# A decoder block with product-key experts: 352 tokens dense and 160 fetched instead of 384 and 128, and a second selection among 112 sums

## The chip, the cores and the metric

The kernel runs on one core of a Trainium2 chip. The metric is device time in microseconds (us) of one execution. Five engines work side by side, each on its own list of instructions in order, and wait for one another through semaphores: TensorE (PE in the profile, with its weight loads as PEld), VectorE (DVE), ScalarE (ACT), GpSimd (POOL) and SyncE (SP, which here only issues transfers). Sixteen DMA engines move data between the memory of the chip and that of the core.

## The reference

The input x has 512 tokens of 1024 numbers. After two token mixers, which the change does not touch, comes an expert layer; this is what matters here:

```python
q = (h @ w_q).reshape(bsz, s, PK_HEADS, PK_DIM)          # 8 heads, 256
s1 = jnp.einsum('bshd,hnd->bshn', q[..., :PK_HALF], kf[:, 0])   # 128 keys
s2 = jnp.einsum('bshd,hnd->bshn', q[..., PK_HALF:], kf[:, 1])
v1, i1 = lax.top_k(s1, PK_TOPK)                            # 16 of 128
v2, i2 = lax.top_k(s2, PK_TOPK)
cand = (v1[..., :, None] + v2[..., None, :]).reshape(bsz, s, PK_HEADS, PK_TOPK * PK_TOPK)
best, c = lax.top_k(cand, PK_TOPK)                         # 16 of 256 sums
e1 = jnp.take_along_axis(i1, c // PK_TOPK, axis=-1)
e2 = jnp.take_along_axis(i2, c % PK_TOPK, axis=-1)
expert = e1 * N_KEYS + e2                                  # of 128 x 128
gate = jax.nn.softmax(best, axis=-1)
...
u_sel = jnp.take(u_tab, et, axis=0)
act = jax.nn.gelu(jnp.einsum('tkd,td->tk', u_sel, xt), approximate=False)
v_sel = jnp.take(v_tab, et, axis=0)
return jnp.einsum('tk,tkd->td', gt * act, v_sel)
```

So every token picks 8 x 16 = 128 of 16384 experts; an expert is one row of u_tab and one of v_tab, 1024 numbers each. The token's output is the sum over its experts of gate times gelu(u . h) times v. A residual and a last norm follow.

## The kernel before

The expert layer is computed in two ways at once. The first 384 tokens (three tiles of 128, DT = 3, TD = 384) are dense: PE computes the scores of all 16384 experts for them, the gates of experts that a token has not picked are zero, and PE multiplies with all of v. The last 128 tokens are fetched: for each of their 128 picks, GpSimd gathers one row of u_tab per token (one token per partition), DVE takes the dot product with the token (`dot`), and later the row of v_tab is gathered and added with its weight (`add_row`).

Numbers in float32r are split in a high and a low half (uH, uL and so on); a product is three matmuls. A score block (`scores`) is 128 experts by all dense tokens: 24 matmuls with 128 columns of weights and 384 moving columns. A unit (`unit`) is 128 experts for the values: for each of three tiles 6 matmuls, with the tile's weights (aH, aL) as stationary and 512 columns of v moving. Four blocks make a group (G = 4); there are 32 groups.

In time the layer has three stages. First the search: DVE selects 16 of 128 for both halves of the keys, forms the 256 sums of a head (`cand`), selects 16 of them by MAX8, FIND_INDEX8 and MATCH_REPLACE8 twice, and picks the expert numbers by comparing with one-hot rows; meanwhile PE works off 40 score blocks ahead (PRE_T = 40), whose gelu is stored to memory (g_dram). POOL makes the low halves of u there. PE's last block of the 40 has transposes inside it which need the result of the search (`across`, semaphore ee_picked). Then the weights stage: 24 score blocks, and between their quarters small matmuls of one-hot rows (oh2, rh, made by DVE and POOL) which lay the gates of 384 tokens out by expert; ACT copies them out (wst) and SyncE stores them (w_dram). Then the loop over the groups: per group PE does four units and two score blocks of the next group, DVE weighs the gelu by the gates (`weigh`), makes the low halves (`a_low`, `v_low`, `u_low`), and between them handles the fetched rows; ACT makes the high halves and the gelu.

DVE's order is written by hand in `step(i, par, more)`: an even group (par = 0) has the dots of 8 rows, an odd one the additions of the same 8 picks. The rows lie in a ring of 8 buffers (SR = 8); POOL fetches the next row into a buffer when `row_used` says that it is free. SyncE loads, per group, four v blocks (`load_v`, one buffer for each, freed by vL), two u blocks for the group after the next, and the gates and stored gelu (`load_wg`). All transfers of SyncE stand in one queue, the gathers of POOL in another. At the end ACT and DVE norm the fetched tile first and then the three dense ones as PE ends them (`tile_done`).

## Time and profile before

| | us |
|---|---|
| timed runs, median of 3 | 1708.78 |
| lowest and highest | 1708.63 and 1710.92 |
| span of the profiled execution, first to last instruction | 1706.8 |
| PE busy | 1694.1 |
| DVE busy | 1393.3 |
| ACT busy | 742.8 |
| POOL busy | 675.9 |

For the profiled execution the page gives its span and no other time; the median of the timed runs is 2.0 us longer. The page has engines' busy time, the span in slices, the chain that ended last, and groups of instructions. In a group of PE, `unit<-h2H,uH 128*128 128x384` reads: weights of 128 rows by 128 columns, 384 moving columns. Matmuls overlap in time, so their lengths add up to more than the span; what one costs is seen from start to start.

### The profile page before, as it was taken

Reading aid. Unit: us, or ns where it says so; the run is one execution under the profiler, and the core shown is the slowest. Engines: PE = TensorE matmul, PEld = TensorE weight load, DVE = VectorE, ACT = ScalarE, POOL = GpSimd, SP = SyncE. Lnnn points to the kernel's source line nnn. Section 1 sums busy time; section 2 is a strip of 40 time slices with the busy share of each in tenths; the row PEclk is TensorE's granted clock in tenths of the full one; section 3 lists DMA queues with packets and bytes.
Section 4 is the critical chain, followed back from the end, with each engine's and each line's share of the span. In section 5 each row is a group of like instructions: output and inputs, shape, how many; then the busy total and the mean of one; then the engine's idle time right before and its main releaser. Section 6 shows DMA issues by size and latency. Waiting matters only on the chain.

```text
span 1706.8 us, 33761 instructions
## 1 busy us (share of the span) xinstructions
PE 1694.1 (99%) x12005; PEld 1498.7 (88%) x12005; DVE 1393.3 (82%) x2763; ACT 742.8 (44%) x1059; POOL 675.9 (40%) x555
## 2 busy tenths in 40 slices
PE   9999999999999999999999999999999999999998
PEld 6878888788888999999998888888888888888887
DVE  5379989565788999999996988887778888777886
ACT  5555445543423333477773433333333333333333
POOL 0000000010253666688873554443435444344440
PEclk9999999999999999999999999999999999999999
DMA  5221132253321555566669999999999999999982
GB/s 186 86 75 40 55 96 77 83 204 123 112 84 70 175 175 170 188 240 231 242 228 358 391 394 392 325 335 345 342 374 343 342 333 338 336 352 354 352 310 98
DMA packets 158288, 399.07 MB, mean 234 GB/s; under 512 B 12512, under 2 KB 78176, under 8 KB 156416
## 3 DMA queue, kind: packets, MB, share of 16 engines
q1 hardware_dynamic: 118496, 252.20, 42.2%
q0 software_dynamic: 39712, 145.77, 22.8%
q8 instruction: 54, 0.88, 0.2%
q14 instruction: 26, 0.21, 0.0%
HBM read 353.75 MB, written 44.04 MB: 233 GB/s over the span
## 4 chain that ended last, share of the span: by engine, by line
PE 84%; DVE 11%; DMA 2%; ACT 1%; issue 1%; SPq 1%; DVEq 0%; ACTq 0%
PE unit L425 84%; DVE oneh L2124 1%; DMA vraw<-v_tab 1%; DVE oneh L2114 1%; DVE ci L2100 1%; DVE ci L2095 1%; DVE oneh L2118 1%; DVE best L2098 1%; DVE cscr L2096 1%; DVE best L2093 1%; DVE cand L2089 1%; DMA g_dram<-ge 0%; SPq L1083 0%; DMA xin<-xT 0%; DVE accs L2201 0%
## 5 line engine op out<-in xcount | busy, mean ns | idle before, releaser
L425 PE MATMUL unit<-h2H,uH 128*128 128x384 f32 x1024 | 349.1, 341 | 0.2 <-ACTq L1493 0.2
L425 PE MATMUL unit<-h2L,uH 128*128 128x384 f32 x1024 | 343.8, 336 | 0.0
L2327 POOL DMA_INDIRECT ring<-u_tab,idx x128 | 204.1, 1594 | 221.1 <-DVE accs L2201 194.8
L425 PE MATMUL unit<-vH,aH 128*128 128x512 f32 x768 | 237.9, 391 | 0.7 <-DVE aL L2176 0.5
L425 PE MATMUL unit<-vH,aL 128*128 128x512 f32 x768 | 237.3, 390 | 0.0
L425 PE MATMUL unit<-vL,aH 128*128 128x512 f32 x768 | 237.2, 390 | 0.0
L2327 POOL DMA_INDIRECT ring<-v_tab,idx x128 | 149.8, 1171 | 198.5 <-DVE ring L2187 188.5
L425 PE MATMUL unit<-h2H,uL 128*128 128x384 f32 x1024 | 204.0, 336 | 0.0
L1167 ACT ACTIVATE ge<-unit 128x384 f32<-128x384 f32 x128 | 62.4, 487 | 321.2 <-PE unit L425 321.2
L425 PEld LDWEIGHTS unit<-h2H,uH 128*128 128x128 f32 x1024 | 192.5, 188 | 2.8 <-issue 0.4
L425 PEld LDWEIGHTS unit<-h2L,uH 128*128 128x128 f32 x1024 | 192.6, 188 | 2.4
L425 PEld LDWEIGHTS unit<-h2H,uL 128*128 128x128 f32 x1024 | 178.3, 188 | 0.0
L2182 DVE TENSOR_TENSOR vL<-vraw,vH 128x1024 fp32r<-128x1024 f32 x128 | 156.1, 1220 | 21.4 <-ACT vH L1167 21.4
L425 PEld LDWEIGHTS unit<-vL,aH 128*128 128x128 f32 x768 | 144.2, 188 | 31.1
L425 PEld LDWEIGHTS unit<-vH,aL 128*128 128x128 f32 x768 | 144.1, 188 | 30.7
L1167 ACT ACTIVATE vH<-vraw 128x1024 fp32r<-128x1024 f32 x128 | 134.9, 1055 | 82.8 <-PE unit L425 58.5
L2201 DVE SCALAR_TENSOR_TENSOR accs<-ring,spa,accs 128x1024 f32<-128x1024 f32 x128 | 164.0, 1281 | 4.7 <-DVE spa L2192 3.3
L425 PEld LDWEIGHTS unit<-vH,aH 128*128 128x128 f32 x768 | 143.1, 188 | 27.4 <-issue 1.0
L2347 POOL TENSOR_SCALAR oh<-cst,e2s 128x128 f32<-128x128 f32 x192 | 146.3, 775 | 29.5 <-PE unit L425 27.8
L2187 DVE SCALAR_TENSOR_TENSOR ring<-ring,h2T 128x1024 f32<-128x1024 f32 x128 | 155.8, 1217 | 0.0
L1167 ACT ACTIVATE aH<-af 128x384 fp32r<-128x384 f32 x128 | 66.7, 521 | 200.2 <-DVE af L2171 164.6
L2275 POOL DMA_DIRECT2D gate_dram<-gst x16 | 8.9, 555 | 330.0 <-ACT gst L1167 330.0
(313 smaller groups left out, 3192.8 us busy)
## 6 DMA issues: line engine op xcount, KB each, us to landing
uraw<-uT SPq DMA_DIRECT2D x128, 512.0 KB, 7.3
vraw<-v_tab SPq DMA_DIRECT2D x128, 512.0 KB, 8.6
wraw<-wall SPq DMA_DIRECT2D x68, 512.0 KB, 3.7
w_dram<-wst SPq DMA_DIRECT2D x12, 2048.0 KB, 6.7
wg<-w_dram SPq DMA_DIRECT2D x31, 768.0 KB, 9.5
g_dram<-ge SPq DMA_DIRECT2D x64, 192.0 KB, 1.9
gl<-g_dram SPq DMA_DIRECT2D x32, 384.0 KB, 10.9
gate_dram<-gst POOLq DMA_DIRECT2D x16, 256.0 KB, 2.3
```

The costliest lines, as they stand in the source:

```text
L425: return pe.matmul(out, lhsT, rhs, start=start, stop=stop, skip_group_check=True)
L1167: return act.activation(out, in_, f, **kw)
L2089: tick(tt(cand[:, :, :, :], bc2(tv[:, t, 0], TOPK), bc1(tv[:, t, 1], TOPK), ALU.add))
L2093: tick(dve.max(best[:, t, hd, 0:8], cd))
L2095: tick(dve.max_index(ci[:, t, hd, 0:8], best[:, t, hd, 0:8], cd))
L2096: tick(dve.match_replace(cscr[:, hd % 2, :], best[:, t, hd, 0:8], cd, -3.0e38))
L2098: tick(dve.max(best[:, t, hd, 8:16], cscr[:, hd % 2, :]))
L2182: tt(vL[:, g, :], vraw[:, g, :], vH[:, g, :], ALU.subtract).then_inc(vl_dve, 1)
L2187: stt(ring[k][:, :], ring[k][:, :], 1.0, h2T[:, :], ALU.mult, ALU.mult, accum_out=spd[:, k:k + 1]).then_inc(row_used, 1)
L2201: stt(accs[:, :], ring[k][:, :], spa[:, k:k + 1], accs[:, :], ALU.mult, ALU.add).then_inc(row_used, 1)
L2327: pool.indirect_dma_start(out=ring[k][:, :], out_offset=None, in_=(u_tab, v_tab)[half], in_offset=bass.IndirectOffsetOnAxis(ap=idx[:, SR * ...
L2347: ins = pool.tensor_scalar(oh2[:, b, k, :], C(C_IOTA), e2s[:, tok:tok + 1], None, ALU.is_equal)
```

## The change

Dense are now the first 352 tokens (TN = 352), fetched the last 160. The additional 32 tokens (XN = 32, tokens 352 to 383) are laid on the 128 partitions as four strips of 32: each strip has the same 32 tokens and a quarter of their 128 picks, so that 32 more rows per partition are gathered in all. The ring has 10 buffers: in each round of two groups 8 rows are of the 128 tokens (SM) and 2 of the 32 (SX).

```diff
 PKH, TOPK, NK = 8, 16, 128
+TOP_I, LOW_J = 4, 4
+NTOP = TOP_I * TOPK
+NCAND = NTOP + (TOPK - TOP_I) * LOW_J
...
+TN = 352
+NB = TN // T_W
+XN = TD - TN
+XS = P // XN
...
-SR = 8
-RING = (169, 173, 191, 195, 199, 203, 149, 153)
+SM, SX = 8, 2
+SR = SM + SX
+RING = (169, 173, 191, 195, 199, 203, 149.5, 153.5, 141.5, 145.5)
...
-    cand = at("cand", 125, [P, PKH, TOPK, TOPK])
+    cand = at("cand", 125, [P, PKH, NCAND])
...
-    ge = at("ge", 183, [P, 2, TD])
-    aH = at("aH", 125, [P, G, TD], F32R)
+    ge = at("ge", 183, [P, 2, TN])
+    aH = at("aH", 125, [P, G, TN], F32R)
...
+    h2X = at("h2X", 93, [P, DC, T])[:, :, TD:]
+    accX = at("accX", 109, [P, DC, T])[:, :, TD:]
```

On PE the 32 tokens are laid out four times by matmuls (`hx`), the score blocks have 352 moving columns, the third tile has 96 columns of weights, and behind its last matmul a matmul with a 0/1 matrix (`fold`) adds the four strips' sums (accX) into its last 32 rows.

```diff
             pe.wait_ge(h_new, 2 * DC)
             for k in range(2):
+                o = begin(f"hx{k}", 5 - k)
+                for c in range(DC // 2):
+                    for q in range(XS):
+                        last = mm(o[strip(q), c * P:(c + 1) * P], h2f[:, 4 * k + c, TN:TD], C(C_ID))
+                last.then_inc(fill_sem(f"hx{k}"), 1)
...
-                    last = mm(bank[4 + s][:, 0:TD], u[:, s, c, :], x[:, c, 0:TD], k == 0, k == 3 * DC - 1)
+                    last = mm(bank[4 + s][:, 0:TN], u[:, s, c, :], x[:, c, 0:TN], k == 0, k == 3 * DC - 1)
...
                 for t in range(DT):
+                    toks = dense(t)
                     for l, r in ((aH, vH), (aH, vL), (aL, vH)):
                         for k in range(2):
-                            last = mm(acc[t][:, k, :], l[:, g, tile(t)], r[:, g, k * 512:(k + 1) * 512], False, final)
+                            last = mm(acc[t][0:toks.stop - toks.start, k, :], l[:, g, toks],
+                                      r[:, g, k * 512:(k + 1) * 512], False, final)
+                    if final and t == DT - 1:
+                        pe.wait_ge(row_used, P // SM * 2 * SR)
+                        for k in range(2):
+                            last = mm(acc[t][P - XN:, k, :], fold[:, :], accX[:, 4 * k:4 * k + 4, :], False, True)
```

SyncE loads 11 instead of 12 blocks of gates, and after the search moves the picks and gates of the 32 tokens into the strips.

```diff
-                sp.dma_start(wg[:, par], w_dram[:, :, bass.ds(q * G, G), :].rearrange("b p e t -> p b e t")
+                sp.dma_start(wg[:, par], w_dram[0:NB, :, bass.ds(q * G, G), :].rearrange("b p e t -> p b e t")
...
+            sp.wait_ge(idx_ready, 2)
+            rest = slice(P - XN, P)
+            gates = best[:, DT - 1].rearrange("p a b -> p (a b)")
+            for q in range(XS):
+                sp.dma_start(idxx[strip(q), :], idxt[rest, strip(q)]).then_inc(x_moved, 16)
+                sp.dma_start(gtx[strip(q), :], gates[rest, strip(q)]).then_inc(x_moved, 16)
+            sp.dma_start(fold[:, :], folds).then_inc(x_moved, 16)
```

ACT copies the strips into h2X, in the space that the shorter h2H leaves free; its own copies and POOL's subtraction for h2 now cover 352 columns.

```diff
+            for k in range(2):
+                wait_filled(act, f"hx{k}")
+                fn(h2X[:, 4 * k:4 * k + 4, :], ps(f"hx{k}").rearrange("p (c n) -> p c n", n=P), ACT.Copy).then_inc(
+                    take_sem(f"hx{k}"), 1)
```

In the search a sum v1[a] + v2[b] can be among the first 16 only if (a + 1)(b + 1) is at most 16 with both in falling order. Kept are all 16 partners of the first 4 and the first 4 partners of the other 12: 64 + 48 = 112. The position among the 112 is turned back into a and b by four more steps.

```diff
+            tick(dve.memset(accX[:, :, :], 0.0))
...
-                tick(tt(cand[:, :, :, :], bc2(tv[:, t, 0], TOPK), bc1(tv[:, t, 1], TOPK), ALU.add))
+                tick(tt(cand[:, :, 0:NTOP].rearrange("p h (a b) -> p h a b", b=TOPK),
+                        bc2(tv[:, t, 0, :, 0:TOP_I], TOPK), bc1(tv[:, t, 1], TOP_I), ALU.add))
+                tick(tt(cand[:, :, NTOP:].rearrange("p h (a b) -> p h a b", b=LOW_J),
+                        bc2(tv[:, t, 0, :, TOP_I:], LOW_J), bc1(tv[:, t, 1, :, 0:LOW_J], TOPK - TOP_I), ALU.add))
...
-                tick(tsc(c1[:, 0, :], cflat, 4, None, ALU.logical_shift_right))
-                tick(tsc(c1[:, 1, :], cflat, TOPK - 1, None, ALU.bitwise_and))
+                tick(tsc(cpart[:, 0, :], cflat, 4, None, ALU.logical_shift_right))
+                tick(tsc(cpart[:, 1, :], cflat, 2, None, ALU.logical_shift_right))
+                after()
+                skipped = NTOP // LOW_J - TOP_I
+                tick(stt(c1[:, 0, :], cpart[:, 1, :], float(-skipped), cpart[:, 0, :], ALU.add, ALU.max))
+                after()
+                tick(stt(cdown[:, 0, :], c1[:, 0, :], float(-TOPK), cflat, ALU.mult, ALU.add))
+                tick(stt(cdown[:, 1, :], c1[:, 0, :], float(-LOW_J), cflat, ALU.mult, ALU.add))
+                after()
+                tick(stt(c1[:, 1, :], cdown[:, 1, :], float(-LOW_J * skipped), cdown[:, 0, :], ALU.add, ALU.max))
...
-            stt(idx[:, :], ee[:, DT, 0, :], float(NK), ee[:, DT, 1, :], ALU.mult, ALU.add).then_inc(idx_ready, 1)
+            for t, dst in ((DT, idx), (DT - 1, idxt)):
+                stt(dst[:, :], ee[:, t, 0, :], float(NK), ee[:, t, 1, :], ALU.mult, ALU.add).then_inc(idx_ready, 1)
```

In the loop the rows 8 and 9 of the ring take their own token and total. The gates' product becomes two (8 and 2 columns). `step` has ten rows at new places.

```diff
-                stt(ring[k][:, :], ring[k][:, :], 1.0, h2T[:, :], ALU.mult, ALU.mult,
-                    accum_out=spd[:, k:k + 1]).then_inc(row_used, 1)
+                row, x = (ring[k][:, :], h2T[:, :]) if k < SM else (by_chunk_of_d(ring[k]), h2X)
+                stt(row, row, 1.0, x, ALU.mult, ALU.mult, accum_out=spd[:, k:k + 1]).then_inc(row_used, 1)
...
-                stt(accs[:, :], ring[k][:, :], spa[:, k:k + 1], accs[:, :], ALU.mult, ALU.add).then_inc(row_used, 1)
+                row, total = (ring[k][:, :], accs[:, :]) if k < SM else (by_chunk_of_d(ring[k]), accX)
+                stt(total, row, spa[:, k:k + 1], total, ALU.mult, ALU.add).then_inc(row_used, 1)
```

```diff
+                rows, m = (idx, SM * i + k) if k < SM else (idxx, SX * i + k - SM)
                 pool.indirect_dma_start(
                     out=ring[k][:, :], out_offset=None, in_=(u_tab, v_tab)[half],
-                    in_offset=bass.IndirectOffsetOnAxis(ap=idx[:, SR * i + k:SR * i + k + 1], axis=0)
+                    in_offset=bass.IndirectOffsetOnAxis(ap=rows[:, m:m + 1], axis=0)
                 ).then_inc(row_loaded[k], 16)
```

The order on DVE in an even group of the loop, from the third weighing to the next group's first (the two lists show the unrolled last round; af, aL, vL, uL are the steps `weigh`, `a_low`, `v_low`, `u_low`; a ring row with spd is a dot). Before:

```order
L2171 TENSOR_TENSOR af<-ge,wg 128x384
L2187 SCALAR_TENSOR_TENSOR ring_190,spd<-ring_190,h2T 128x1024
L2176 TENSOR_TENSOR aL<-af,aH 128x384
L2138 TENSOR_TENSOR uL<-uraw,uH 128x1024
L2187 SCALAR_TENSOR_TENSOR ring_191,spd<-ring_191,h2T 128x1024
L2182 TENSOR_TENSOR vL<-vraw,vH 128x1024
L2187 SCALAR_TENSOR_TENSOR ring_192,spd<-ring_192,h2T 128x1024
L2171 TENSOR_TENSOR af<-ge,wg 128x384
L2187 SCALAR_TENSOR_TENSOR ring_193,spd<-ring_193,h2T 128x1024
L2176 TENSOR_TENSOR aL<-af,aH 128x384
L2138 TENSOR_TENSOR uL<-uraw,uH 128x1024
L2182 TENSOR_TENSOR vL<-vraw,vH 128x1024
```

And now, on DVE at the same place, where ring_203 and ring_204 are the two new buffers:

```order
L2252 SCALAR_TENSOR_TENSOR ring_199,spd<-ring_199,h2T 128x1024
L2199 TENSOR_TENSOR uL<-uraw,uH 128x1024
L2252 SCALAR_TENSOR_TENSOR ring_200,spd<-ring_200,h2T 128x1024
L2243 TENSOR_TENSOR vL<-vraw,vH 128x1024
L2252 SCALAR_TENSOR_TENSOR ring_201,spd<-ring_201,h2T 128x1024
L2232 TENSOR_TENSOR af<-ge,wg 128x352
L2252 SCALAR_TENSOR_TENSOR ring_202,spd<-ring_202,h2T 128x1024
L2237 TENSOR_TENSOR aL<-af,aH 128x352
L2199 TENSOR_TENSOR uL<-uraw,uH 128x1024
L2252 SCALAR_TENSOR_TENSOR ring_203,spd<-ring_203,h2X 128x1024
L2243 TENSOR_TENSOR vL<-vraw,vH 128x1024
L2252 SCALAR_TENSOR_TENSOR ring_204,spd<-ring_204,h2X 128x1024
```

The group's last vL had seven dots ahead of it and now has nine; one dot stands behind it as before.

On PE between the keys' matmuls and the first score block (cst,h2f and cst,x are transposes of the fetched tile). Before:

```order
L425 MATMUL unit<-keys,qt 128x128 x8
L425 MATMUL unit<-cst,rs_152 128x1 x4
L940 MATMUL unit<-cst,h2f 128x128 x8
L945 MATMUL unit<-cst,x_72 128x128 x8
L966 UNCONDITIONAL_BRANCH
L966 ISA
L425 MATMUL unit<-h2H,uH 128x384
```

And now:

```order
L450 MATMUL unit<-keys,qt 128x128 x8
L450 MATMUL unit<-cst,rs_152 128x1 x4
L450 MATMUL unit<-cst,h2f 32x128 x32
L971 MATMUL unit<-cst,h2f 128x128 x8
L976 MATMUL unit<-cst,x_72 128x128 x8
L997 UNCONDITIONAL_BRANCH
L997 ISA
L450 MATMUL unit<-h2H,uH 128x352
```

The 32 matmuls of the strips stand ahead of the transposes, and all score blocks come behind them.

## Rows read from the trace of the kernel before

**Rows 1.** The page: busy time of each engine, share of the span, instructions.
```profile
PE 1694.1 (99%) x12005; PEld 1498.7 (88%) x12005; DVE 1393.3 (82%) x2763; ACT 742.8 (44%) x1059; POOL 675.9 (40%) x555
```
**Rows 2.** Stretches: length, then PE, PEld, DVE, ACT, POOL busy; clock, DMA share, GB/s.
```profile
548.10:716.80 168.70, 167.53 (x969) 167.16 (x969) 162.91 (x372) 64.34 (x91) 108.25 (x43) 1.00 0.51 167
716.80:903.70 186.90, 186.32 (x1347) 185.56 (x1345) 173.42 (x597) 137.71 (x145) 148.54 (x197) 1.00 0.66 239
940.00:965.00 25.00, 24.84 (x121) 21.60 (x120) 24.43 (x30) 10.09 (x16) 17.20 (x10) 1.00 1.06 382
965.00:990.00 25.00, 25.00 (x124) 22.11 (x123) 24.17 (x34) 10.24 (x15) 11.73 (x11) 1.00 1.04 395
1114.80:1164.30 49.50, 49.50 (x241) 43.73 (x240) 40.64 (x53) 17.72 (x26) 23.15 (x16) 1.00 0.95 346
```
**Rows 3.** Timeline of PE: start us, length us, what, count; wait in brackets.
```profile
22.35 0.39 PE L425 MATMUL unit<-hH,wloH 128*96 128x512 f32 x1
22.57 0.40 PE L425 MATMUL unit<-hH,wloL 128*96 128x512 f32 x1
22.81 0.63 PE L425 MATMUL unit<-hL,wloH 128*64 128x512 f32 x2
...
541.44 1.98 PE L425 MATMUL unit<-xgH,wL 128*128 128x512 f32 x8
543.26 2.02 PE L425 MATMUL unit<-keys,qt 128*128 128x128 f32 x16
...
550.93 1.55 PE L425 MATMUL unit<-h2H,uL 128*128 128x384 f32 x8
552.32 0.33 PE L425 MATMUL unit<-h2H,uH 128*128 128x384 f32 x1
```
**Rows 4.** Timeline of PE: starts of units (0,0), (0,3), (1,3), (30,3).
```profile
915.38 0.72 PE L425 MATMUL unit<-vH,aH 128*128 128x512 f32 x2 [0.54 <-DVE aL L2176]
...
932.27 0.62 PE L425 MATMUL unit<-vH,aH 128*128 128x512 f32 x2
...
957.37 0.70 PE L425 MATMUL unit<-vH,aH 128*128 128x512 f32 x2 [0.16 <-DVE vL L2182]
...
1675.89 0.61 PE L425 MATMUL unit<-vH,aH 128*128 128x512 f32 x2
```
**Rows 5.** Timeline of PE: weights of 64 columns, in pairs for two column halves.
```profile
279.76 0.66 PE L425 MATMUL unit<-cst,gdev 128*64 128x128 f32 x8
```
**Rows 6.** Groups of the page's kind, PE: float32 matmuls of 512 columns; count, busy, mean.
```profile
L425 PE MATMUL unit<-v_in,cst 128*128 128x512 f32 x8 | 4.5, 639 | 0.0
```
**Rows 7.** Waits from 548.1 to 716.8: engine, line, for whom: us, times, longest.
```profile
PE unit L974 <- DVE ee L2127: 1.2, 1, 1.2
```
**Rows 8.** Groups of DVE: the second selection and the sums; last, the first selection.
```profile
L2098 DVE MAX8 best<-cscr 128x8 f32<-128x256 f32 x32 | 13.7, 428 | 1.1
L2089 DVE TENSOR_TENSOR cand<-tv 128x2048 f32<-128x2048 f32 x4 | 11.2, 2795 | 0.3
...
L2062 DVE MAX8 tv<-scr 128x8 f32<-128x128 f32 x64 | 14.0, 281 | 0.6
```
**Rows 9.** Groups of DVE, the fetched rows: additions and dots.
```profile
L2201 DVE SCALAR_TENSOR_TENSOR accs<-ring,spa,accs 128x1024 f32<-128x1024 f32 x128 | 164.0, 1281 | 4.7 <-DVE spa L2192 3.3
...
L2187 DVE SCALAR_TENSOR_TENSOR ring<-ring,h2T 128x1024 f32<-128x1024 f32 x128 | 155.8, 1217 | 0.0
```
**Rows 10.** Waits from 716.8 to 903.7, of DVE.
```profile
DVE uL L2138 <- ACT uH L1167: 9.1, 19, 0.6
```
**Rows 11.** Transfers: line, engine, count, KB each, us from issue to landing.
```profile
wg<-w_dram SPq DMA_DIRECT2D x31, 768.0 KB, 9.5
...
gl<-g_dram SPq DMA_DIRECT2D x32, 384.0 KB, 10.9
```
**Rows 12.** Timelines of DVE and ACT at the loop's start.
```profile
930.53 1.22 DVE L2182 TENSOR_TENSOR vL<-vraw,vH 128x1024 fp32r<-128x1024 f32 x1
...
936.09 1.06 ACT L1167 ACTIVATE vH<-vraw 128x1024 fp32r<-128x1024 f32 x1 [6.71 <-DMA vraw<-v_tab]
```

More of the change, by code:

```diff
@@ L223, in build @@
     idx = at("idx", 9, [P, P], U32)
+    idxt = at("idxt", 9.5, [P, P], U32)
+    idxx = at("idxx", 10, [P, XN], U32)
+    gtx = at("gtx", 10.125, [P, XN])
+    fold = at("fold", 10.25, [P, XN])
+    h2X = at("h2X", 93, [P, DC, T])[:, :, TD:]
+    accX = at("accX", 109, [P, DC, T])[:, :, TD:]
     ring = [at(f"ring{k}", o, [P, D]) for k, o in enumerate(RING)]
```

61 lines of the change are left out of this document (39 added, 22 removed).

## The prediction

> **What bounds the kernel now.** I read the page first: TensorE (PE) is busy 99% of the span [rows 1]. A busy PE is not yet a bound, so I went to the stretches, and then to the order of time inside each. From 548 us on there are three stages, all with PE at 99% or more, at the full granted clock (1.00) [rows 2]: the search (548 to 717), where PE works off 40 score blocks while VectorE (DVE) does the second selection; the building of the weights (717 to 904), with 24 score blocks; and the loop of 32 groups (904 to 1700). DVE is at 97%, 93% and 82% in them.
>
> What one matmul costs is its pitch, start to start, since durations overlap. Eight of 384 columns start at 550.93 and the next block at 552.32: 0.174 us each. Eight of 512 columns go from 541.44 to 543.26: 0.2275 us each [rows 3]. The difference, 0.054 us for 128 columns, is 0.42 ns per column, so the moving columns set the pitch. Weights of 128 columns are no floor here: 16 matmuls of 128 columns take 2.02 us, at most 0.13 us each [rows 3]. So PE's work, not a wait, bounds all three stages, and what the change takes from PE counts until another engine is late.
>
> **The change part by part.** Scores. Each of the 128 blocks has 24 matmuls and loses 32 columns in each: 32 x 0.42 ns = 13.4 ns, 0.32 us a block. 40 blocks in the search are 12.8 us, 24 beside the weights 7.7 us, 62 in the loop 19.8 us. The two blocks between 904 and 915 give nothing: there PE waited 0.54 us for aL [rows 4], whose chain begins at a transfer and not at PE.
>
> Values. The third tile's weights shrink to 96 columns, but its matmuls still stream 512: same count, same pitch. Where the kernel has 96-column weights with 512 moving columns, the starts are 0.22 and 0.24 us apart (22.35, 22.57, 22.81) [rows 3] against 0.2275, so I take 0. The Trainium skill (TensorE: Matmul & The Clock Gate, "The mechanism" and "LDWEIGHTS (loading the stationary operand)") says that a weight load overlaps a running matmul only in another row group and lasts columns / 1.2 GHz; by that the 768 matmuls of this tile would each lose 27 ns, 20 us in all, and the kernel would take 1656. The trace speaks against it: at most 0.13 us holds a load and a matmul of 128 columns, which one after the other would be 107 + 53 ns by the page.
>
> New PE work ahead of the search: 32 matmuls for hx, two records each as for the keys (8 in the program, 16 in the trace [rows 3]), so 64. The nearest row has strips of 64 columns in pairs, 8 in 0.66 us [rows 5], at most 0.083 us each. At that price it is 5.3 us; if four strips overlap where there two do, half, 2.6; without any overlap 64 x 0.13 = 8.3 [rows 3]. The strips lie in different columns as in that row, and its 0.66 holds the last one's whole length, so I take 1.8. ACT's two copies run beside the transposes that follow. At the end the fold is 2 matmuls of 512 columns, 4 records at 4.5/8 = 0.56 us [rows 6]: 2.2 us, fully exposed, since it stands behind the last matmul and ahead of the last tile's norm.
>
> Search on DVE. PE waited 1.2 us for its end [rows 7], so the two were level, and PE alone could not have become faster. A MAX8 over 256 sums takes 428 ns, one over 128 takes 281 [rows 8], so at 112 about 263; I take 150 ns off each of the five steps of the 32 heads, 24 us. The sums themselves shrink from 2048 to 896 per tile: 11.2 us [rows 8] becomes 4.9. New are four small index steps a tile, a second index product and a memset of 1024: 17 x 0.3 (a 128-wide step like MAX8, 0.28 [rows 8]) + 1.3 (an addition of 1024 [rows 9]) = 6.4 us. Net 24 us against the 12.8 that PE saves: the cover holds with about 10 us, and PE's wait of 1.2 goes too. If the search did not shrink, PE would wait and this stage would give nothing. SyncE's nine small transfers wait for idxt; behind them stand only the u loads beside the weights, which come after PE's 40 blocks anyway. Stage: -14.0.
>
> Weights stage. The weights are still built for 384 tokens; only PE's scores shrink. DVE is busy 173.4 of 186.9 us [rows 2] and waited 9.1 us for uH [rows 10], an ACT copy that stands behind a copy out of PE's bank. PE's new need is 179.2. If DVE's waits stayed whole, 173.4 + 9.1 = 182.5 would rule (-4.4); as they follow PE they should shrink. I take -7.4.
>
> Loop. From unit (1,3) at 957.37 to (30,3) at 1675.89 there are 29 groups: 24.78 us each [rows 4]. PE's new need is 24.78 - 2 x 0.32 = 24.13. DVE is busy 40.6 us in two groups [rows 2]; it gets two dots (1.22) and two additions (1.28) [rows 9], 5.0 us, and 0.2 for a second gate; 16 steps of 384 columns lose about 0.05 each, 0.7. That is 45.1 us in 48.3: 93%, not the bound. Transfers per group: 2 u, 4 v and 8 fetched rows of 512 KB, wg 768 KB, gl 384 KB [rows 11], 8.52 MB or 344 GB/s, as the window says (346) [rows 2]. Now 10 rows, wg 704, gl 352 KB: 9.47 MB. At 395 GB/s, which the engines moved at share 1.04 in 965 to 990 [rows 2], that takes 23.98 us: just under PE's 24.13. This is the tightest point of the change.
>
> Loop start. In the first two groups DVE has no lead: unit (0,3) started at 932.27, its vL (930.53 + 1.22) was there 0.5 us before, and unit (1,3) waited 0.16 for vL [rows 4, 12]. Two more rows now stand ahead of that vL in DVE's order: 2.3 us, and PE arrives earlier. That costs about 1.9 us in the first group. In the second the row work partly hides behind the v transfer (ACT waited 6.7 us for vraw [rows 12]), and 1.5 us more remain: 3.4, less 0.7 that PE waited before. I take +3 (2 to 6). After that DVE gains at most 24.13 - 22.6 = 1.5 us a group, but transfers only 0.15, so the lead stays small and a late row is felt; for that I take +2 over the loop, from 0 to 12 (0.4 us a group).
>
> **Sum.** 1.8 - 14.0 - 7.4 - 19.8 + 3 + 2 + 2.2 = -32.2 us. The span of the profiled execution is 1706.8; the timed runs' median is 1708.8, 2.0 us more, which I leave as it is. So 1676.6.
>
> **The rivals.** First, the transfers set the pace of the loop but do not slow it. At 382 GB/s, the lowest of the full stretches (940 to 965) [rows 2], a group takes 24.8 us, as now; the loop gives nothing, and 1708.8 + 1.8 - 14.0 - 7.4 + 2.2 + 3 = 1694.4. For it: the margin is 0.15 us in 24. Against: in the full stretch that follows PE was busy 25.00 of 25 us [rows 2].
>
> Second, slower: fetched rows crowd out v and u. If the 346 GB/s of the steady loop were what the engines can give and not what is asked, a group took 27.4 us, 32 x 2.6 = 83 more: 1708.8 - 17.4 + 83 = 1774. It ends slower from 25.3 us a group on, 374 GB/s. Against it: 395 was moved for 25 us at a time. The Trainium skill (DMA: Bandwidth & Descriptors, "Specifications") gives about 358 GB/s as the HBM limit of a core; by that a group would take 26.5 us and the kernel 1745. The trace exceeds it, with 395.
>
> Third, the change does not shorten PE: were 0.174 us a floor of the weight load, nothing in the three stages would fall, and hx, fold and loop start less the 1.2 us wait would leave 1708.8 + 1.8 + 2.2 + 3 - 1.2 = 1714.6. Against: the 0.13 us above.
>
> Fourth, the 96-column weights do shorten the values: were the 0.22 the true pitch, 768 x 7.5 ns = 5.8 us less, 1670.8. Against: the 0.24 beside it.
>
> **How the numbers follow.** Forecast 0.77; first rival 0.11, of which 0.02 ends within 0.2%; second 0.06; third 0.04; fourth 0.02. A measurement of this kernel tells about 0.2% (3.4 us) from no change. Faster: 0.77 + 0.09 + 0.02 = 0.88; same 0.02; slower 0.06 + 0.04 = 0.10. Range: the low end takes loop start at 2, the steady loss at 0, two hidden blocks in full and the 0.3 of the weights stage, 1673, less 3 for the rounding of the pitches: 1670. The high end takes in the first rival with hx at the 2.6 and a little of its 5.3: 1696. Left out are the second and third rival and the edges of the others, together under 0.2.
>
> **What would show it.** Score matmuls of 352 columns at 0.160 us; value matmuls of 96 at 0.227; no PE wait for DVE at the end of the search, which ends about 12 us sooner; the weights stage about 7 us shorter with DVE near 97%; the loop at 24.1 us a group with transfers at about 390 GB/s and DVE at 93%; two short PE waits for vL in the first groups; 2 us of fold. Wrong would be a period over 24.5 us with ACT waiting for vraw or DVE for rings, or PE waiting for rh in the weights stage.

## The result, and the profile after

The changed kernel takes 1698.0 us (median of the timed runs, 1696.0 to 1699.0) against 1709.5 for the kernel before in the same session: a ratio of 0.9932, 95% interval 0.9920 to 0.9943. Forecast were 1676.6 us, in a range of 1670 to 1696. PE's shorter score matmuls came out nearly as forecast; two thirds of the forecast gain of 32.2 us did not arrive. The two profiled executions (spans 1706.8 and 1696.2) put the difference into stretches. In seven kernels with the same search as the changed one that stage took 160.4 to 163.6 us, so a single execution tells it to 2 us or so.

| stretch | before, us | after, us | difference | forecast |
|---|---|---|---|---|
| up to the first score block (hx lies here) | 548.1 | 552.3 | +4.2 | +1.8 |
| search, up to the first weight batch | 169.5 | 161.7 | -7.8 | -14.0 |
| weights, up to unit (0,0) | 197.8 | 189.6 | -8.2 | -7.4 |
| loop of 32 groups | 785.1 | 784.9 | -0.2 | -14.8 |
| after the last unit (fold lies here) | 6.3 | 7.6 | +1.3 | +2.2 |

The page of the changed kernel, where [rows 1] stood before, shows more work on VectorE (DVE) and GpSimd (POOL), and PE at 99% as before:

```profile
PE 1673.5 (99%) x12073; PEld 1445.5 (85%) x12073; DVE 1453.1 (86%) x2897; ACT 733.9 (43%) x1061; POOL 783.5 (46%) x619
```

The stretches of the changed kernel, with the columns of [rows 2]: search, weights, the first 24.4 us of the loop, the next 24, and two groups of the steady loop.

```profile
552.30:714.00 161.70, 157.63 (x970) 156.62 (x970) 155.30 (x382) 64.19 (x93) 110.98 (x44) 0.99 0.52 170
714.00:903.60 189.60, 189.29 (x1416) 188.70 (x1416) 176.10 (x599) 138.19 (x148) 151.74 (x202) 1.00 0.70 252
903.60:928.00 24.40, 22.50 (x106) 18.18 (x107) 20.19 (x32) 6.00 (x9) 18.05 (x13) 1.00 1.03 392
928.00:952.00 24.00, 20.59 (x94) 16.77 (x92) 18.82 (x22) 9.42 (x14) 10.19 (x8) 0.93 1.04 394
...
1114.80:1163.60 48.80, 48.80 (x242) 41.24 (x241) 45.36 (x62) 17.24 (x25) 29.63 (x21) 1.00 1.04 397
```

PE is short by 4.1 us in the search, hardly in the weights stage, and by 5.3 us in the 48 us at the loop's start. In the steady loop it never waits, DVE is at 93% and the transfers run at 397 GB/s, all as forecast. But the 48.8 us are two groups: one takes 24.40 us, not 24.13.

**The steady loop.** PE's timeline in it: the start of a score block, its last eight matmuls, and the unit that follows (its three tiles).

```profile
1143.48 0.32 PE L450 MATMUL unit<-h2H,uH 128*128 128x352 f32 x1
...
1146.05 1.45 PE L450 MATMUL unit<-h2H,uL 128*128 128x352 f32 x8
1147.34 0.62 PE L450 MATMUL unit<-vH,aH 128*128 128x512 f32 x2
...
1148.73 0.62 PE L450 MATMUL unit<-vH,aH 128*128 128x512 f32 x2
...
1150.12 0.62 PE L450 MATMUL unit<-vH,aH 128*96 128x512 f32 x2
...
1151.50 0.63 PE L450 MATMUL unit<-vH,aH 128*128 128x512 f32 x2
```

The 24 score matmuls take 3.86 us, 0.161 each: the forecast's 0.160. But the 18 value matmuls take 4.16 us, 0.231 each, where [rows 3] had 0.2275, and those of the two unchanged tiles lose as much as those with 96 columns. From 1100 to 1600 us the mean pitch is 232.1 ns with 128 columns (983 matmuls) and 230.6 with 96 (492); before it was 227.8. For the 72 value matmuls of a group that is 0.27 us.

**The loop's start.** The first groups took 25.16, 25.20 and then 24.77 us before; they take 30.31, 30.44 and then 24.40 now. Beyond its own steady pace the start costs 12.0 us, against 0.8 before. PE's three waits there, and two of the lines behind the second:

```profile
922.26 0.69 PE L450 MATMUL unit<-vH,aH 128*128 128x512 f32 x2 [1.85 <-DVE vL L2243]
...
933.95 0.73 PE L450 MATMUL unit<-vH,aH 128*128 128x512 f32 x2 [3.41 <-DVE aL L2237]
...
935.71 1.05 PE L450 MATMUL unit<-vH,aH 128*128 128x512 f32 x2
936.57 1.05 PE L450 MATMUL unit<-vL,aH 128*128 128x512 f32 x2
...
954.71 0.70 PE L450 MATMUL unit<-vH,aH 128*128 128x512 f32 x2 [2.35 <-DVE vL L2243]
```

Behind the second wait, of 3.4 us, PE runs at its lower clock, 1.2 GHz (the granted clock is 0.50 from 936 to 938): 935.71 to 936.57 is 0.86 us for two matmuls, 0.43 each. The same comes behind the third wait (0.50 from 956 to 958). Fourteen such matmuls in the first two groups cost 2.8 us beside the 7.6 of the waits. The second wait is a chain that begins at a transfer, as ACT's timeline shows:

```profile
931.08 1.06 ACT L1211 ACTIVATE vH<-vraw 128x1024 fp32r<-128x1024 f32 x1 [12.47 <-DMA vraw<-v_tab]
```

**The end of the search.** PE's waits there, where [rows 7] had 1.2 us, are longer, not gone:

```profile
PE unit L1005 <- DVE best L2130: 3.0, 1, 3.0
PE unit L450 <- DVE oh L2217: 0.7, 1, 0.7
PE unit L1005 <- DVE ee L2187: 0.4, 1, 0.4
```

### The profile page after: what moved, and what is told of

The parts are those of the page before. It is cut to its first block, busy times and chain, and to the rows that moved or that the text cites. A ratio compares the mean times of both kernels' runs of the same rounds, so it can differ in the third digit from the quotient of the medians.

```text
span 1696.2 us, 34154 instructions
## 1 busy us (share of the span) xinstructions
PE 1673.5 (99%) x12073; PEld 1445.5 (85%) x12073; DVE 1453.1 (86%) x2897; ACT 733.9 (43%) x1061; POOL 783.5 (46%) x619
## 4 chain that ended last, share of the span: by engine, by line
PE 85%; DVE 11%; DMA 2%; ACT 1%; issue 1%; SPq 1%; DVEq 0%; ACTq 0%
PE unit L450 84%; DVE oneh L2184 2%; DMA vraw<-v_tab 1%; DVE oneh L2178 1%; DVE ci L2152 1%; DVE ci L2147 1%; DVE cand L2140 1%; DVE oneh L2174 1%; DVE best L2150 1%; DVE cw L2171 1%; DVE cscr L2148 0%; DVE c L2161 0%; DVE accs L2267 0%; DVE best L2145 0%; DMA g_dram<-ge 0%
## 5 line engine op out<-in xcount | busy, mean ns | idle before, releaser
L450 PE MATMUL unit<-h2H,uH 128*128 128x352 f32 x1024 | 335.3, 329 | 0.2 <-ACTq L1541 0.2
L450 PE MATMUL unit<-h2L,uH 128*128 128x352 f32 x1024 | 330.1, 324 | 0.0
L450 PE MATMUL unit<-vH,aH 128*128 128x512 f32 (+1 forms) x768 | 240.9, 395 | 7.8 <-DVE vL L2243 4.2
L450 PE MATMUL unit<-vL,aH 128*128 128x512 f32 (+1 forms) x768 | 242.6, 397 | 0.0
L450 PE MATMUL unit<-vH,aL 128*128 128x512 f32 (+1 forms) x768 | 240.4, 394 | 0.0
L450 PEld LDWEIGHTS unit<-h2H,uH 128*128 128x128 f32 x1024 | 193.0, 188 | 4.6 <-issue 0.4
L450 PEld LDWEIGHTS unit<-h2L,uH 128*128 128x128 f32 x1024 | 194.2, 190 | 2.8
L450 PE MATMUL unit<-h2H,uL 128*128 128x352 f32 x1024 | 192.0, 325 | 0.0
L1211 ACT ACTIVATE aH<-af 128x352 fp32r<-128x352 f32 x128 | 63.6, 497 | 279.2 <-DVE af L2232 277.2
L450 PEld LDWEIGHTS unit<-vH,aL 128*128 128x128 f32 (+1 forms) x768 | 138.5, 180 | 41.6
L450 PEld LDWEIGHTS unit<-vH,aH 128*128 128x128 f32 (+1 forms) x768 | 136.4, 180 | 42.2 <-issue 6.1
L450 PEld LDWEIGHTS unit<-vL,aH 128*128 128x128 f32 (+1 forms) x768 | 138.2, 180 | 40.1
L450 PEld LDWEIGHTS unit<-h2H,uL 128*128 128x128 f32 x1024 | 167.9, 188 | 0.0
```

The costliest lines, as they stand in the source:

```text
L450: return pe.matmul(out, lhsT, rhs, start=start, stop=stop, skip_group_check=True)
L1211: return act.activation(out, in_, f, **kw)
```

## The experiments: the pitch of the value matmuls

Two theories: weights of 96 columns slow the matmuls around them (A), or the two added rows per group slow PE through their traffic (B). The first kernel makes all weights 128 columns wide again by zeros, and leaves the rest of the change alone.

```
-    af = at("af", 3, [P, 2, TN])            (aH and aL likewise)
+    af = at("af", 3, [P, 2, TD])
+            tick(dve.memset(af[:, :, TN:TD], 0.0))
-                    toks = dense(t)
+                    toks = tile(t)
```

> The changed kernel, with the third tile's weights widened back to 128 columns: columns 352 to 383 of af are zeroed once and split with the rest, so every matmul of the sum over V has weights of 128 columns again, while the scores stay at 352 tokens and the ten fetched rows per group stay. In the changed kernel the value matmuls come 0.230 to 0.235 us apart (0.227 before) and a group takes 24.40 us where 24.13 was forecast. Theory A, a switch between weights of 96 and 128 columns slows the matmuls behind it: they fall back to 0.227 us, a group takes 24.1 us, and the time is some 8 us under the changed kernel's 1698, near 1690. Theory B, the matmuls are slowed by the traffic of the ten rows (memory and engines more crowded): the pitch and the 24.40 us stay, and the time stays at 1697 to 1699. The search and the first two groups of the loop should not move under either.

Measured: 1687.4 us, ratio 0.9871 (0.9854 to 0.9887), 10.6 us under the changed kernel. One unit, and the start of the next, in the steady loop:

```profile
1144.29 0.62 PE L450 MATMUL unit<-vH,aH 128*128 128x512 f32 x2
...
1148.37 0.62 PE L450 MATMUL unit<-vH,aH 128*128 128x512 f32 x2
```

4.08 us for 18 matmuls, 0.227 each; a group takes 24.05 us. The transfers still run at 393 GB/s and the first two groups still take 30.7 and 30.5 us. Theory A holds, B falls.

The next kernel leaves the two rows out and keeps the 96 columns.

```
-SM, SX = 8, 2
+SM, SX = 8, 0
```

> The changed kernel with 352 dense tokens, in which the 32 other tokens of the third tile are left out: their two rows per group are neither fetched nor multiplied nor added, so eight rows per group as before. Theory A (switch of weight width): a group still takes 24.40 us in the steady loop. Theory B (traffic of the two added rows): the value matmuls come 0.227 us apart again and a group takes 24.13 us, some 8 us less over the loop. On the first two groups, which took 30.3 us each instead of 24.4: if the transfers queued at the loop's start are what delays vraw, four gathers fewer in that stretch bring them back to about 25.2 us each as before the change, 10 us less, so 1688 by A and 1680 by B; if they stay near 30 us, the cause is not the added rows. If neither helps, 1698.

Measured: 1690.8 us, ratio 0.9893 (0.9877 to 0.9910). The steady group stays at 24.40 us to the hundredth, though the transfers fall to 349 GB/s: B falls a second time. (The gain lies at the loop's start, below.) Then the 96 columns alone, in the kernel before:

```
+                            n = P if t < DT - 1 else 96
-    last = mm(acc[t][:, k, :], l[:, g, tile(t)], ...)
+    last = mm(acc[t][0:n, k, :], l[:, g, t * P:t * P + n], ...)
```

> The kernel before, in which the third tile's weights in the sum over V are 96 columns wide instead of 128: 32 tokens of that tile are left out of the sum, and nothing else is changed (384 tokens in the scores, eight rows per group). Theory A (switch of weight width): a group goes from 24.77 to about 25.04 us, so the time goes up by about 8 us, to 1717 or 1718. Theory B (traffic): no change, 24.77 us and 1709.5 within 1.5. A third possibility, which was a rival of the prediction: matmuls with 96 columns are quicker, by 6 us and more in all.

Measured: 1715.0 us, ratio 1.0030 (1.0018 to 1.0041). A group goes from 24.77 to 24.93 us, with value matmuls at 230 ns (128 columns) and 231 (96). So less work in the array made this kernel slower by 5.5 us. Is it the switch between the widths? Every second unit went through the tiles backwards, which halves the switches:

```
-                for t in range(DT):
+                for t in range(DT) if final or g % 2 == 0 else reversed(range(DT)):
```

> The changed kernel, in which every second unit of the sum over V goes through the three tiles backwards (the last unit excepted), so that a group has 4 switches between weights of 96 and 128 columns instead of 8; its widths, instructions and bytes stay. A group takes 24.40 us in the changed kernel and 24.05 with all weights 128 columns wide. Theory A1, each switch costs a share: half of the 0.35 us stays, a group takes 24.2 to 24.25 us, and the time falls by 4 to 6 us, to 1692 to 1694. Theory A2, a loop with both widths in it is slow throughout, whatever the order: 24.40 us and 1698.

Measured: 1698.9 us, ratio 0.9932 (0.9918 to 0.9945), a group 24.41 us. The price per switch (A1) falls. In before96 the 128-column matmuls do fall back to 227 ns; what they lose lies in the nine or so behind each 96-column tile, which repeat the stretch behind a score block (233, 236, 224, 231, 236, 228, 232, 231 ns). In reverse the same stretch runs through the second of two adjoining tiles of 96 columns, so a change of width is not what it takes. One width of 96 columns everywhere, and then 64 beside 128, were the last two of this series (the edit of before96 with other numbers):

> The kernel before with weights of 96 columns in all three tiles of the sum over V (32 tokens of each of the three tiles are left out of it). With 128 columns everywhere a group takes 24.77 us, with 96 in the third tile alone 24.93 us and every value matmul, of 96 and of 128 columns, 230 to 231 ns. If 96 columns are slow in themselves: 230 to 231 ns for all of them and 24.93 us per group. If only the mixture of the two widths is slow: 227 to 228 ns and 24.77 us per group, time 1709 within 3.

> The kernel before with weights of 64 columns in the third tile of the sum over V (64 tokens of it are left out), 128 in the other two. If any mixture of widths is slow: about 24.93 us per group, as with 96 columns. If it hangs on 96 columns, which is no half of 128: 24.77 us, as with 128 everywhere.

Single runs of 1714.9 and 1711.6 us, against 1709.1 for the kernel before beside them; the traces tell more. all96 takes 24.95 us per group, its value matmuls 230 ns each. One unit of it, 4.14 us long:

```profile
1144.14 0.62 PE L425 MATMUL unit<-vH,aH 128*96 128x512 f32 x2
...
1148.28 0.62 PE L425 MATMUL unit<-vH,aH 128*96 128x512 f32 x2
```

before64 takes 24.85 us, with 230 ns at 64 columns and 228 at 128. So narrow weights are slow in themselves, without any mixture: by 2 ns a matmul against the mean of 228 in the kernel before, by 3 against the 227 at which its 128-column matmuls settle. Beside 96 columns the 128-column matmuls lose 2 ns on the mean in a loop with scores of 384 columns (230.0 against 227.9) and 5 in one with 352 (232.1 against the padded kernel's 226.8), and beside 64 columns hardly any (228.3). Why the engine does that is open; what it costs is not.

## The experiments: the loop's start

In norow the first two groups took 25.54 and 26.44 us. Four gathers fewer (two rows, their u and their v) gave back 8.8 of the 11.1 us that the start had got longer, with no matmul at the lower clock (in the profiled execution, which is 2.7 us under the median of the four). So the rows are the cause, but in two ways at once: norow also takes their dots out of DVE's order, and of PE's waits the one behind the late v transfer (3.4 us) goes, while the waits for vL fall from 4.2 to 2.4 us only. How the gathers act shows in the queues of the changed kernel's first 24 us (904 to 928) and of the kernel before (915 to 939). q0 carries the gathers, q1 SyncE's loads; packets, MB, share of 16 engines.

```profile
q0 software_dynamic: 1828, 6.65, 70.8%
q1 hardware_dynamic: 2145, 2.74, 32.0%
```

```profile
q0 software_dynamic: 1582, 5.76, 60.8%
q1 hardware_dynamic: 2524, 3.71, 42.8%
```

Both move 9.4 to 9.5 MB with the engines full (the shares add up to 103 and 104%): what the gathers gain, the loads of v, u, wg and gl lose. The Trainium skill (DMA: Bandwidth & Descriptors, "Queues, rings and completion order") says that an engine takes packets from its queues in turn; the changed kernel's counts are near that (1828 and 2145 packets, where a gather's holds 3.6 KB and a load's 1.3 KB on the mean), those of the kernel before are not (1582 and 2524), so it is not shown here that this is what shares out the bytes. SyncE is held up as well, as its timeline in the changed kernel shows: an issue of gl takes 15 us, where one took 10.6 in the kernel before, and the vraw request behind it goes out at 933. The vraw that ACT waits for until 931 is not that one: it had gone out at 911, with the two that follow it, and was 20 us on its way, against 15 for the same one before.

```profile
911.19 4.87 SPq L1114 DMA_DIRECT2D vraw<-v_tab  x3
...
917.88 15.35 SPq L1120 DMA_DIRECT2D gl<-g_dram  x1
933.49 0.36 SPq L1114 DMA_DIRECT2D vraw<-v_tab  x1
```

Is it the order of the requests (C) or the bytes (D)? On the kernel with padded weights I changed the order of the requests, and moved ACT's wait for the stored gelus behind the first vH; no bytes change:

```
-            for s in range(2):
-                act.wait_ge(g_stored[s], 16 * NPRE // 2)
             def step(i, par, more):
...
+                for s in range(2):
+                    act.wait_ge(g_stored[s], 16 * NPRE // 2)
                 own_gelu(q, 0)
...
+            for g in range(2):
+                wait_low(sp, 0, g)
+                load_v(1, g)
             load_wg(1, 1)
```

> The kernel with 128-column weights padded with zeros (1687.4), in which only the start of the loop is put in another order: ScalarE waits for the stored gelus only before its first own gelu and not before the first vH, and SyncE asks for the vraw rows of groups 1's first two units as soon as vL frees them, ahead of the wg, gl and uraw loads. In the kernel it starts from, the first two groups take 30.7 and 30.5 us instead of 24.05, TensorE's waits there are 2.5 (vL of unit 3), 4.1 (aL behind a late vraw) and 2.8 us (vL of unit 3), and 15 matmuls behind the waits run at twice the pitch. Theory C, the order of the requests decides (vraw was asked for late, at 911, behind blocked requests): the wait for vraw goes with the slow matmuls behind it, 4 to 8 us less, 1680 to 1683. Theory D, the bytes decide (14 MB asked for in the first group against 9.5 in a later one, so some 11 us more at 400 GB/s whatever the order): the waits only move to the rows or to another group, and the time stays within 2 us of 1687.4.

Measured: 1684.6 us, ratio 0.9845 (0.9827 to 0.9863), 2.8 us less. The first group is down to 24.73 us, but the second takes 27.72 and the fourth 28.49: most of the wait moved. Then fewer bytes at the start: vL and three ring buffers change places, so that five rows and not two are fetched during the weights stage.

```
-RING = (169.5, 173.5, 191, 195, 199, 203, ...)     vL at 76
+RING = (169.5, 173.5, 80.5, 84.5, 88.5, 76, ...)   vL at 191
-            for n in range(2):
+            for n in range(5):
                 hots(n)
                 fetch(n)
...
+            dve.wait_ge(acc_begun, 1)                (DVE, ahead of the loop)
```

> The kernel with 128-column weights padded with zeros (1687.4), in which five rows instead of two are fetched during the stage of the weights: three ring buffers change places with vL, into memory that is free there. 1.5 MB less are asked for at the loop's start. Theory D (bytes decide): 3.7 us of transfers less at 400 GB/s, 3 to 6 us less time with the matmuls at twice the pitch, 1682 to 1684. Theory C (order decides): GpSimd also reaches the last rows some 3.7 us earlier, so their gathers are still ahead of vraw; 0 to 2 us less. If three more fetches on GpSimd delay its one-hot rows in the weights stage, up to 3 us are added there.

Measured: 1683.7 us, ratio 0.9850 (0.9832 to 0.9867), 3.7 us less, which is 1.5 MB at 400 GB/s. The weights stage got no longer (189.1 us). Both edits together:

> Both edits of the loop's start at once, on the kernel with padded weights: five rows fetched in the weights stage, and the vraw rows of group 1 asked for first. Alone they gave 3.7 and 2.8 us. If bytes decide: the gain of the order is not added to that of the earlier rows, since the transfers run at 394 to 400 GB/s through the first groups in both; 1682 to 1684. If the order decides as well: the gains add up, 1680 to 1681.

Measured: 1682.7 us, ratio 0.9836 (0.9823 to 0.9849): 4.7 us, less than the 6.5 of the sum. Neither theory stands alone. For firstv D had allowed 2 us at most and C had asked for 4 to 8; for early C had allowed 2 and D had asked for 3 to 6. By medians early gives 0.9 us more than firstv, by means 0.4 less (one of firstv's four runs took 1680.3), so which part is larger is not told. The two together fell where D had put them (1682 to 1684) and not at the full sum (1680 to 1681): the two gains overlap. My reading, argued and not shown by a run of its own, is that the loop opens with a debt of bytes. At 397 GB/s asked for in the steady loop there is next to nothing to pay it from, and PE stands still until it is paid.

## The experiments: the end of the search

By the groups of DVE, the selections did fall by the forecast 24 us (75.0 to 51.0; the MAX8 of [rows 8] that took 428 ns takes 278 now). Yet from its copy into iow, ahead of the first sums, to the last ee DVE's chain went from 158.3 to 151.6 us only. The rest went up by 17.6 us where I had set it at nothing. Four of the groups that took it, in the changed kernel's search:

```profile
L2140 DVE TENSOR_TENSOR cand<-tv 128x384 f32<-128x384 f32 x4 | 11.0, 2752 | 0.0
...
L2171 DVE CAST cw<-c 128x128 uint16<-128x128 uint32 x8 | 8.4, 1097 | 0.1
...
L2161 DVE SCALAR_TENSOR_TENSOR c<-cpart 128x128 uint32<-128x128 uint32 x4 | 7.8, 1942 | 0.1
...
L2138 DVE TENSOR_TENSOR cand<-tv 128x512 f32<-128x512 f32 x4 | 2.8, 690 | 0.3
```

An addition of 384 elements takes four times what one of 512 takes; in the kernel of the next test it takes 954 ns. The timelines of POOL and DVE in the first tile show what happens:

```profile
573.40 2.42 POOL L2389 TENSOR_TENSOR uL<-uraw,uH 128x1024 fp32r<-128x1024 f32 x1 [1.41 <-ACT uH L1211]
577.27 2.48 POOL L2389 TENSOR_TENSOR uL<-uraw,uH 128x1024 fp32r<-128x1024 f32 x1 [1.45 <-ACT uH L1211]
```

```profile
573.53 2.43 DVE L2161 SCALAR_TENSOR_TENSOR c<-cpart 128x128 uint32<-128x128 uint32 x1
576.00 0.29 DVE L2163 SCALAR_TENSOR_TENSOR cdown<-c,ci 128x128 f32<-128x128 uint32 x1
...
577.22 2.67 DVE L2171 CAST cw<-c 128x128 uint16<-128x128 uint32 x2
```

The operation that begins just after POOL's subtraction ends 0.14 us after it (575.96 and 575.82), and its neighbours of the same size take 0.29. The Trainium skill (SBUF — State Buffer, "Who interferes with whom") says that DVE and GpSimd share a pair of ports as an exclusive lock; the trace agrees, with these 2.43 us beside 0.29. The test is to cut POOL's instruction into four:

```
+                for c in range(0, DC, 2):
-                pool.tensor_tensor(uL[:, slot % 2, :, :], ...)
+                    last = pool.tensor_tensor(uL[:, slot % 2, c:c + 2, :], ...)
```

> The changed kernel, in which GpSimd makes uL of the search stage in four pieces of two chunks (some 0.6 to 0.7 us each) instead of one of 2.4 us. In the changed kernel short VectorE operations of the search that need 0.26 to 0.43 us took 2.4 to 2.6 us when they began beside that subtraction, and ended 0.1 to 0.3 us after it. Theory A, such an operation waits for GpSimd's whole operation: they shrink to under 1 us, VectorE's chain from the second selection to ee gets 8 to 15 us shorter, TensorE's waits at the end of the search (about 6 us with the matmuls behind them) shrink to 1 or 2, and the time falls by about 4 us to 1694. Rival, the two engines only share a rate, so that the same overlap costs the same however it is cut: VectorE's sum of busy time stays within 3 us, and the time stays at 1698, or rises by the added starts on GpSimd if uL then comes late.

Measured: 1705.0 us, ratio 0.9977 (0.9967 to 0.9986), 7 us over the changed kernel. The first half of theory A holds: c<-cpart takes 293 ns on the mean where it took 1942, cw 497 (1097), the oneh product 2713 (4382), and DVE's work outside the selections falls from 104.7 to 75.4 us. The second half does not follow, as the waits of the search show (PE's and DVE's):

```profile
PE unit L450 <- POOL uL L2390: 9.5, 5, 2.6
```

```profile
DVE gsum L2126 <- ACT best L1211: 35.6, 1, 35.6
```

Now POOL is the one that loses its turn: four pieces with what lies between them take 3.6 us and more, and PE waits for uL. And DVE's lead ends in a wait for ACT's exponentials, which stand in ACT's order behind 36 blocks.

How much is the smaller selection worth here? First the changed kernel with the old one:

```
-    cand = at("cand", 125, [P, PKH, NCAND])                (two additions fill it, six index operations follow)
+    cand = at("cand", 125, [P, PKH, TOPK, TOPK])
+                tick(tt(cand[:, :, :, :], bc2(tv[:, t, 0], TOPK), bc1(tv[:, t, 1], TOPK), ALU.add))
+                tick(tsc(c1[:, 0, :], cflat, 4, None, ALU.logical_shift_right))
+                tick(tsc(c1[:, 1, :], cflat, TOPK - 1, None, ALU.bitwise_and))
```

> The changed kernel with 352 dense tokens and ten rows, but the second selection looks among all 256 sums again, with its two index operations of before. Reading 1, from the two traces: the selections themselves are 24 us shorter in the changed kernel, but the new index arithmetic and the short operations that now begin beside GpSimd's subtraction give most of it back, so that VectorE's chain is only 6 us shorter; then TensorE's waits at the search's end go from 6 to about 12 us and the time from 1698 to about 1704. Reading 2, the prediction's: the chain is 24 us shorter by the change; then the old selection costs 16 to 20 us, and the time is 1714 to 1718. Rival 3: the waits come from something else than VectorE (ACT's exponentials, the transpositions), and the time stays at 1698.

Measured: 1705.2 us, ratio 0.9972 (0.9961 to 0.9983): reading 1. DVE's chain is 161.4 us. The wait shows up elsewhere, as "PE unit L450 <- ACT uH" of 11.1 us: ACT stands waiting for DVE's subtraction that precedes the exponentials, and the next uH behind it. Then the kernel before with the new selection, the same edit the other way:

> The kernel before with the new selection among 112 sums and its index arithmetic, and nothing else of the change (384 dense tokens, eight rows per group). TensorE waited about 2 us at the end of the search for ee. Reading 1 (VectorE's chain 6 us shorter): those waits go, 1 to 2 us less, 1707.5 to 1709. Rival: the operations fall beside GpSimd's subtractions so that the chain isn't shorter at all: 1709.5 within 1, with the waits still there.

Measured: 1708.2 us, ratio 0.9994 (0.9984 to 1.0004), which is no difference, chain 156.5 us, PE's wait for ee gone. Here PE had only that wait to win. But 13.4 us of this chain are a wait for ACT's exponentials, so DVE's own work in it fell by 15.6 us (153.4 to 137.8), more than twice what the changed kernel's chain lost. That points to how the steps of a selection fall beside POOL's subtractions; no run fixes it.

```profile
DVE gsum L2083 <- ACT best L1172: 13.4, 1, 13.4
```

Last, fewer operations: the index arithmetic writes straight into cw, and its two conversions a tile disappear.

```
-                tick(stt(c1[:, 0, :], cpart[:, 1, :], ..., cpart[:, 0, :], ALU.add, ALU.max))
+                tick(stt(cwh[0], by_head(cpart[:, 1, :]), ..., by_head(cpart[:, 0, :]), ALU.add, ALU.max))
-                for j in range(2):
-                    tick(dve.tensor_copy(cw[:, j, :, :], c1[:, j, :]...))
```

> The kernel with 128-column weights padded with zeros (1687.4), in which the index arithmetic of the new selection writes its results as 16-bit integers straight into cw, so that the two conversions into cw of each tile (8.4 us of VectorE in the changed kernel's search, three of them 2.48 us behind GpSimd's subtraction) are gone. If VectorE's chain at the search sets TensorE's waits at its end (about 6 us with the slow matmuls behind them): the chain gets 4 to 8 us shorter, the waits shrink to 1 to 2 us, and the time falls by 3 to 5 us, to 1683 or 1684. Rival: the operation behind the removed ones begins beside the same subtraction and takes its 2.5 us instead, the chain loses under 2 us, and the time stays within 1.5 us of 1687.4.

Measured: 1687.7 us against 1687.4: the rival. DVE's chain is 151.9 us, not shorter than the padded kernel's 150.5. The eight casts into cw, 4.0 us there (8.4 in the changed kernel), are gone. But the steps that now write and read cw take 17.1 us, where the same steps took 11.0. A part of that is their own (0.38 us undisturbed where it was 0.28), the rest is waiting: in the first tile, where the padded kernel's two casts into cw took 2.67 us, the two casts into tiw now take 2.51. First the padded kernel's rows, then those of fuse, and fuse's first tile:

```profile
L2172 DVE CAST cw<-c 128x128 uint16<-128x128 uint32 x8 | 4.0, 544 | 0.1
...
L2165 DVE SCALAR_TENSOR_TENSOR cdown<-c,ci 128x128 f32<-128x128 uint32 x4 | 3.3, 832 | 0.0
L2162 DVE SCALAR_TENSOR_TENSOR c<-cpart 128x128 uint32<-128x128 uint32 x4 | 3.3, 813 | 0.1
L2164 DVE SCALAR_TENSOR_TENSOR cdown<-c,ci 128x128 f32<-128x128 uint32 x4 | 3.2, 812 | 0.1
...
L2167 DVE SCALAR_TENSOR_TENSOR c<-cdown 128x128 uint32<-128x128 f32 x4 | 1.2, 293 | 0.1
```

```profile
L2173 DVE SCALAR_TENSOR_TENSOR cw<-cdown 128x128 uint16<-128x128 f32 x4 | 7.2, 1796 | 0.1
...
L2167 DVE SCALAR_TENSOR_TENSOR cw<-cpart 128x128 uint16<-128x128 uint32 x4 | 5.1, 1269 | 0.1
...
L2170 DVE SCALAR_TENSOR_TENSOR cdown<-cw,ci 128x128 f32<-128x128 uint16 x4 | 3.3, 836 | 0.1
...
L2171 DVE SCALAR_TENSOR_TENSOR cdown<-cw,ci 128x128 f32<-128x128 uint16 x4 | 1.5, 376 | 0.0
```

```profile
576.01 2.51 DVE L2176 CAST tiw<-ti 128x128 uint16<-128x128 uint32 x2
578.55 4.57 DVE L2179 TENSOR_TENSOR oneh<-cw,iow 128x2048 uint16<-128x2048 uint16 x2
```

Between the selections the chain advances in steps of POOL's subtraction, one every 3.87 us, PE's time for a block. Removing an operation handed its wait to others. All three edits (early rows, vraw first, fewer operations) in one kernel were the last run:

> The three edits together on the kernel with padded weights: five rows fetched in the weights stage, the vraw rows of group 1 asked for first, and the index arithmetic written straight into cw. By the sums of the runs so far: 3.7 to 5 us at the loop's start and 3 to 5 at the end of the search, 1678 to 1681. If the search's end only lets the loop start earlier into the same queue of transfers, 1681 to 1683.

Measured: 1683.1 us, ratio 0.9841 (0.9828 to 0.9854), no better than the first two: its loop start is the shortest (7.2 us over the steady pace, 9.3 in earlyv), but its search took 163.5 us against 160.4. The best version is thus the changed kernel with padded weights and the two edits of the loop's start, 1682.7 us; the padding alone gives 10.6 of its 15.2 us over the changed kernel.

## Why the prediction was wrong, step by step

- **Scores: right.** 0.161 us a matmul against 0.160; in the loop of the padded kernel a group falls by 0.72 us, where 2 x 0.32 was forecast. The 0.08 more is a slow stretch behind each score block: before, the first nine or so value matmuls came at 224 to 236 ns, and with 352-column scores and 128-column weights only the first one does (231).
- **Values: this step failed.** "Same count, same pitch ... so I take 0" measured +0.35 us a group (24.40 against 24.05), 11 us in all. The rows 0.22 and 0.24 about 0.2275 were two single differences, and their mean of 0.23 was just what came. I read them as rounding; 3 ns in 227, on 2304 matmuls, was outside what two such rows can tell, and I set no bound above 0. The fourth rival and the page quoted with this step went the wrong way: narrower weights cost.
- **hx, fold: right to about a microsecond.** hx took 1.96 us where 1.8 was set. The first score block comes at 551.2 us in the median of eleven kernels with hx, and at 549.1 in five without, +2.1; the rest of the +4.2 in the table is the spread of single executions. The fold's four records took 1.9 us, and the end grew by 1.3 where 2.2 was set.
- **Search: mis-sized, -14.0 against -7.8.** PE's matmuls saved 11.7 us of the forecast 12.8 (960 of them; a block of 24 takes 4.160 and 3.867 us, 173.3 and 161.1 ns a matmul). The failing step is "net 24 us ... the cover holds with about 10 us". The selections gave their 24, but "17 x 0.3" for the small steps, and 4.9 us for the sums, took each operation's time alone. Beside POOL they cost 17.6 us more than I set, so that DVE's chain fell by 6.7 us where PE's work fell by 11.7: PE lost 3.9 us more than before to waits and the slow matmuls behind them. The stretched rows were in the trace of before as well (oneh<-cw at 2.03 us on the mean, 1.2 undisturbed); I priced new operations by undisturbed ones.
- **Weights: right, -8.2 against -7.4.** DVE is busy 176.1 of 189.6 us, 93% and not the 97 that I named, and its waits for uH shrank from 9.1 to 6.9 us, 4.8 of which is one wait at the end; PE waited 0.2 us. The two blocks at the stage's end, which I had set at nothing, gave theirs as well: PE's wait of 0.54 us for aL behind them is gone.
- **Loop start: mis-sized, +11.1 against +3 (2 to 6).** The waits for vL were forecast, 1.9 and 1.5 us, and came as 1.85 and 2.35. What was missed is the wait for v itself. I had weighed transfers over a whole group, in the steady loop, and not the first two groups, where the ring is filled and refilled while the first v, u, wg and gl are due. [rows 2] showed 382 and 395 GB/s there, the most the engines gave: a row to be read as full.
- **Steady loss of +2 (0 to 12): none.** In none of the 30 groups behind the start did PE wait, at 397 GB/s. The first two rivals, transfers that set the pace or crowd out v and u, describe the start and nothing behind it.

The sum with these sizes: search +6.2, loop start +8.1, values +10.9 (0.35 us in 31 groups), steady loss -2.0, the slow stretch behind the scores -2.5, the part up to the first score block +2.4, weights -0.8, fold -0.9: together +21.4, and 1676.6 becomes 1698.0.

## What to carry to other kernels

Cut the moving columns to shorten a matmul, not the stationary ones: a weight tile that is padded with zeros to 128 columns cost nothing here and gave 10.6 us over one of 96. Price a new VectorE operation by rows of the same stage in which GpSimd works beside it, and ask what it steps on: where the chain is released by GpSimd's instructions, neither its length nor its count of operations is what you count. Weigh the bytes of a loop's first trips by themselves; a loop that asks for nearly all that the transfers have moved (397 GB/s here) has little to pay back with what its start has borrowed.

## What the hardware showed that was not expected

- Weights of 64 or 96 columns with 512 moving columns: 230 ns a matmul in the loop of the kernel before, 228 on the mean with 128 columns there, settled at 227.
- Cutting GpSimd's subtraction into four shortened VectorE's work in the same stage by 29 us and lengthened the subtraction itself from 2.8 to 3.6 us: the lock moves the wait, it does not end it.
- With gathers in flight, 70.8% of the transfer engines' time went to them, and an issue of a 352 KB load on SyncE took 15.4 us, against 10.8 in the steady loop.
